# SSD decays of a hybrid decoder step: one minimum per chunk on VectorE, and the rest of the exponent added by ScalarE as a bias per head

## The chip, the cores and the metric

The kernel runs on one core of a Trainium2 chip. The metric is the device time of one execution in microseconds (us); the median of three runs stands for the kernel. Five engines of the core work from their own instruction queues, each strictly in order: PE (TensorE, matrix products), DVE (VectorE), ACT (ScalarE), POOL (GpSimd) and SP (which issues DMAs). They meet only at semaphores: an instruction waits until a counter that another engine raises has reached a value.

## The reference, cut to what matters

One inference step of a two-layer decoder: layer 0 is dilated attention, layer 1 a Mamba-2 SSD mixer. There are 512 prompt tokens and 8 sample sequences of 4 tokens. The change lies in the chunked scan of the SSD mixer, which treats 32 heads in 4 groups of 8 and the prompt in 4 chunks of 128 tokens:

```python
acs = jnp.cumsum(dt_t * a, axis=-1)                  # per head, within a chunk
seg = acs[..., :, None] - acs[..., None, :]
decay = jnp.exp(jnp.where(tri, seg, -jnp.inf))       # i >= j
cb = jnp.einsum('ncigs,ncjgs->ncgij', cc, bc)
wts = cb[:, :, :, None] * decay * dt_t[..., None, :]
y_diag = jnp.einsum('ncgeij,ncjgep->ncigep', wts, xc)
decay_end = jnp.exp(acs[..., -1:] - acs) * dt_t
states = jnp.einsum('ncjgs,ncgej,ncjgep->ncgeps', bc, decay_end, xc)
```

`a` is negative, so `acs` falls along a chunk, and `exp(acs_i - acs_j)` is at most 1 where it counts (i >= j). The kernel computes `decay * dt` at once, as the exponential of `acs_i - acs_j + log(dt_j)`, and keeps the exponent of the unused half (i < j) from growing by taking a minimum.

## The kernel before

The program runs in phases: a norm, the attention (more than half of the time), a merge, the SSD phase (from about 873 to 1292 us), and a last phase. PE multiplies in fp32 by three products of parts (high by high, low by high, high by low), so each weight tile needs a copy to the high part on ACT (`whi`) and a subtraction for the low part on DVE or POOL (`wlo`).

In the SSD phase PE works through 48 tiles of the projection (`project`, in four quarters per tile: slots), and between the slots all engines walk one common list, `SSD_EVENTS`. It is made of hand-written times (`SCAN`, for each group e from 0 to 3) and sorted once; every engine takes from it the items it has a part in, in that order. So the order on each engine is fixed by the list and does not depend on how long anything takes.

The items of a group that matter here, with k = 0 for the sample tokens and k = 1 to 4 for the chunks of the prompt:

- SG k: the decays. DVE fills `decay` (128 rows j by 8 heads by 128 columns i) from `bc`, in which a DMA has laid `acs` of the chunk along the free axis in all rows; ACT takes the exponential (`chunk_decays`), then also makes `chunk_decay` and `grown`, two exponentials of `bc`.
- `to_end`, the last column of the decays, 128 rows by 8 heads, is also made by ACT in SG k. POOL multiplies it with the rows of x in XE k (`x_end`), which PE needs for ST k (the states).
- WT k: DVE multiplies the decays with `cb`, in place; PE needs them for YD k.
- X k: PE turns x, and ACT copies it out of PSUM (`x_rows`). OF: PE multiplies the old sample state with C into the PSUM tile `held`; OC: ACT copies `held` to `state_rows`; OS: PE multiplies `state_rows` (8 matmuls of 128x32).
- YO k: PE multiplies the state with C, and DVE scales the product by `grown` into `tmp`. HN 0 to 7: PE makes the new sample states in PSUM, and DVE adds them to `h`.

The small products of PE share three PSUM banks in turn (`small`): before the n-th of them PE waits until the (n-3)-th has been read out. Two consequences are used below: the 5th product HN 4 cannot start before DVE has read out the bank three places earlier, and OS cannot start before ACT has done OC.

On ACT the list puts SG 2, X 2, SG 3 and OC of a group directly behind each other (in groups 1 to 3 with the copies of a projection tile among them or behind them). On DVE, SG 4 stands directly ahead of the scaling of YO 3.

Of the kernel before, what the change touches and what calls it, by code (L numbers as in the profile page):

```python
# [10 lines left out]
ALU = mybir.AluOpType  # L11
ACT = mybir.ActivationFunctionType
AX = mybir.AxisListType.X

P = 128
# [4 lines left out]
NS = NB * NT  # L20
TOK = SEQ + NS
HALF = TOK // 2
TT = SEQ // P + 1
# [1899 lines left out]
HG = 8  # L1923
NHEADS = NG * HG
# [9 lines left out]
LAST = TT - 1  # L1934
# [138 lines left out]
def ssd_phase(nc, uhi, ulo, ident, ring_w, proj, held_sb, early, w_in_dram, w_out, tables, params, states, y_dram, p_out, s_out_dram, scratch):  # L2073
# [9 lines left out]
    with ExitStack() as ctx:  # L2083
        m = Mem(nc, ctx, "sd")
# [7 lines left out]
        dta = m.sb("dta", [P, TT, NHEADS])  # L2092
        dt_log = m.sb("dt_log", [P, TT, NHEADS])
        acs = m.sb("acs", [P, TT, NHEADS])
        par = m.sb("par", [P, 2, XBC, PAR])
        conv = m.sb("conv", [P, 2, WIDE])
        tails = m.sb("tails", [P, 2, XBC, TAIL])
# [12 lines left out]
        bc = m.sb("bc", [P, 2, HG, P])  # L2110
        decay = m.sb("decay", [P, 2, HG, P])
        grown = m.sb("grown", [P, 2, 4, P])
        grown_s = m.sb("grown_s", [P, 4, NS])
        to_end = m.sb("to_end", [P, 2, HG])
# [40 lines left out]
        seg_ready, te_ready, decay_ready, grown_ready = s("seg_ready"), s("te_ready"), s("decay_ready"), s("grown_ready")  # L2155
# [355 lines left out]
        def _(act):  # L2511
# [81 lines left out]
            def chunk_decays(e, k):  # L2593
                n, c = 5 * e + k, CHUNKS[k]
                act.wait_ge(seg_ready, n + 1)
                if n >= 2:
                    act.wait_ge(x_end_ready, n - 1)
                act.activation(to_end[:, n % 2, :], decay[:, n % 2, :, P - 1], ACT.Exp).then_inc(te_ready, 1)
                act.wait_ge(te_ready, 4 * e + k)
                x = decay[:, n % 2].rearrange("p h i -> p (h i)")  # L2600
                act.activation(x, x, ACT.Exp).then_inc(decay_ready, 1)
                if c == 0:
                    act.sem_inc(grown_ready, 1)
                    return
                act.wait_ge(state_ready, 4 * e + k - 2)
                act.wait_ge(off_ready, 4 * e + (2 if k == 4 else 0))
                act.activation(chunk_decay[:, n % 2, :], bc[:, n % 2, :, P - 1], ACT.Exp)
                both(grown[:, n % 2], bc[:, n % 2]).then_inc(grown_ready, 1)
# [4 lines left out]
            for _, item, e in SSD_EVENTS:  # L2613
                what = item[0]
                k = item[1] if len(item) > 1 else None
# [28 lines left out]
                elif what == "AC":  # L2644
# [3 lines left out]
                    b = bank(item, e)  # L2648
# [38 lines left out]
                elif what == "X":  # L2687
                    n, r = 5 * e + k, ROWS[CHUNKS[k]]
# [5 lines left out]
                elif what == "XP":  # L2694
# [3 lines left out]
                    x = x_end[0:NS, (5 * e) % 2, :]  # L2698
# [14 lines left out]
                elif what == "FN":  # L2713
                    x = var[:, k * HALF:(k + 1) * HALF]
# [7 lines left out]
        def _(dve):  # L2722
# [62 lines left out]
            for _, item, e in SSD_EVENTS:  # L2785
                what = item[0]
                k = item[1] if len(item) > 1 else None
# [10 lines left out]
                elif what == "AC":  # L2798
                    dve.wait_ge(setup_act, 4)
                    dve.wait_ge(acs_ready, 1)  # L2800
                    dve.tensor_tensor(acs[:, 0:LAST, :], acs[:, 0:LAST, :], dt_log[:, 0:LAST, :], ALU.subtract)
                    dve.tensor_tensor(acs[0:NS, LAST, :], acs[0:NS, LAST, :], dt_log[0:NS, LAST, :], ALU.subtract) \
                        .then_inc(shifted, 1)
                elif what == "CB":
                    filled(dve, item, e)
# [17 lines left out]
                elif what == "SG":  # L2823
                    n, c = 5 * e + k, CHUNKS[k]
                    r = ROWS[c]
# [4 lines left out]
                    if n >= 2:  # L2830
                        dve.wait_ge(weights_ready, n - 1)
                        dve.wait_ge(diag_ready, n - 1)
                    for h in range(HG):
                        at = HG * e + h
                        if k == 0:
                            b = bc[0:NS, n % 2].rearrange("p h i -> p (h i)")[:, h * NS:(h + 1) * NS]
                        else:
                            b = bc[:, n % 2, h, :]
                        last = dve.tensor_scalar(decay[0:r, n % 2, h, 0:r], b, acs[0:r, c, at:at + 1],  # L2839
                                                 dt_log[0:r, c, at:at + 1], ALU.subtract, ALU.min)  # L2840
                    last.then_inc(seg_ready, 1)
                elif what == "TE":
                    n = 5 * e
# [9 lines left out]
                elif what == "WT":  # L2853
                    n, c = 5 * e + k, CHUNKS[k]
                    dve.wait_ge(decay_ready, n + 1)
                    if k == 0:
                        dve.wait_ge(cs_ready, e + 1)
                        x = decay[0:NS, n % 2, :, 0:NS]
                        dve.tensor_tensor(x, x, cb_s[:, :].unsqueeze(1).broadcast_to([NS, HG, NS]), ALU.mult) \
                            .then_inc(weights_ready, 1)  # L2860
                    else:
                        dve.wait_ge(cb_ready, e + 1)
                        x = decay[:, n % 2]
                        dve.tensor_tensor(x, x, cb[:, c, :].unsqueeze(1).broadcast_to([P, HG, P]), ALU.mult) \
                            .then_inc(weights_ready, 1)
# [4 lines left out]
                elif what == "YD":  # L2870
                    n, c = 5 * e + k, CHUNKS[k]
                    r = ROWS[c]
# [4 lines left out]
                    for j in range(4):  # L2877
                        at = 4 * e + j
                        last = dve.scalar_tensor_tensor(out=y[:, e % 2, j, span[c]], in0=xbc[:, e % 2, X_AT + j, span[c]],
                                                        scalar=d_col[:, at:at + 1], in1=bank(item, e)[:, j * r:(j + 1) * r],  # L2880
                                                        op0=ALU.mult, op1=ALU.add)
# [257 lines left out]
```

## Time and profile before

| | |
|---|---|
| median of 3 runs | 1358.43 us (1355.84, 1358.43, 1359.29) |
| the profiled execution | 1357.99 us, of which the span from first to last instruction is 1355.9 us |
| PE matmul busy | 1305.3 us (96% of the span) |
| DVE busy | 798.9 us (59%) |
| ACT busy | 631.0 us (47%) |
| POOL busy | 485.0 us (36%) |
| granted clock of PE, mean over the span | 0.991 |

Busy shares are means over stages with different limits. Where PE is nearly always busy, the time of a stage is PE's work plus PE's waits, and what an edit on another engine is worth is read from the rows that name PE as the one that waits. The granted clock is 1.00 at 2.4 GHz and 0.5 at 1.2 GHz; in a window a value between says for which share of it the lower level held.

### The profile page before, as it was taken

Reading aid. Unit: us, or ns where it says so; the run is one execution under the profiler, and the core shown is the slowest. Engines: PE = TensorE matmul, PEld = TensorE weight load, DVE = VectorE, ACT = ScalarE, POOL = GpSimd, SP = SyncE. Lnnn points to the kernel's source line nnn. Section 1 sums busy time; section 2 is a strip of 40 time slices with the busy share of each in tenths; the row PEclk is TensorE's granted clock in tenths of the full one; section 3 lists DMA queues with packets and bytes.
Section 4 is the critical chain, followed back from the end, with each engine's and each line's share of the span. In section 5 each row is a group of like instructions: output and inputs, shape, how many; then the busy total and the mean of one; then the engine's idle time right before and its main releaser. Section 6 shows DMA issues by size and latency. Waiting matters only on the chain. (4 is left out here: it accounts for less than half of the span.)

```text
span 1355.9 us, 29088 instructions
## 1 busy us (share of the span) xinstructions
PE 1305.3 (96%) x11346; PEld 1253.9 (92%) x11346; DVE 798.9 (59%) x1570; ACT 631.0 (47%) x1412; POOL 485.0 (36%) x414
## 2 busy tenths in 40 slices
PE   5999999999999999999999999899998999999997
PEld 4999999999999999999999999898997989979997
DVE  4445454553465444645445256576979879697464
ACT  4333342433333433333335264377576766765352
POOL 0555432455323553334642233003334343252031
PEclk9999999999999999999999999899999999999999
DMA  6484333663436643438533174333463735643351
GB/s 193 124 231 119 99 103 111 168 173 92 113 83 182 180 105 85 124 112 260 136 97 90 38 235 123 105 106 111 142 182 111 205 104 156 199 146 109 89 175 67
DMA packets 313544, 182.49 MB, mean 135 GB/s; under 512 B 75248, under 2 KB 302272, under 8 KB 313024
## 3 DMA queue, kind: packets, MB, share of 16 engines
q1 hardware_dynamic: 313408, 180.64, 46.6%
q8 instruction: 90, 1.47, 0.5%
q14 instruction: 46, 0.38, 0.1%
HBM read 155.01 MB, written 46.41 MB: 149 GB/s over the span
## 5 line engine op out<-in xcount | busy, mean ns | idle before, releaser
L1878 POOL TENSOR_TENSOR wlo<-w,whi 128x1024 fp32r<-128x1024 f32 x95 | 228.4, 2404 | 421.1 <-ACT whi L1518 421.1
L1355 PE MATMUL at_proj<-uhi,whi 128*128 128x272 f32 x1536 | 334.3, 299 | 2.5 <-PEq L3032 1.9
L1355 PE MATMUL at_proj<-uhi,wlo 128*128 128x272 f32 x1536 | 318.3, 289 | 0.0
L1355 PE MATMUL at_proj<-ulo,whi 128*128 128x272 f32 x1536 | 318.0, 288 | 0.0
L1518 ACT ACTIVATE whi<-w 128x1024 fp32r<-128x1024 f32 x95 | 100.7, 1060 | 333.1 <-PE at_proj L1355 306.2
L1355 PEld LDWEIGHTS at_proj<-uhi,whi 128*128 128x128 f32 x1536 | 239.8, 190 | 5.8 <-issue 2.2
L1355 PEld LDWEIGHTS at_proj<-ulo,whi 128*128 128x128 f32 x1536 | 242.3, 189 | 0.0
L1355 PEld LDWEIGHTS at_proj<-uhi,wlo 128*128 128x128 f32 x1536 | 241.1, 189 | 0.0
L2363 PE MATMUL kept<-uhi,whi 128*128 128x272 f32 (+1 forms) x744 | 163.4, 300 | 2.7 <-DVE wlo L2763 1.9
L2363 PE MATMUL kept<-uhi,wlo 128*128 128x272 f32 (+1 forms) x744 | 154.7, 289 | 0.0
L2363 PE MATMUL kept<-ulo,whi 128*128 128x272 f32 (+1 forms) x744 | 154.6, 288 | 0.0
L1665 DVE TENSOR_TENSOR at_straight<-at_proj,at_cos 128x544 f32<-128x544 f32 x60 | 43.3, 722 | 154.3 <-PE at_proj L1355 153.3
L2363 PEld LDWEIGHTS kept<-uhi,whi 128*128 128x128 f32 x744 | 118.5, 190 | 10.8 <-issue 5.2
L2363 PEld LDWEIGHTS kept<-ulo,whi 128*128 128x128 f32 x744 | 117.6, 189 | 0.0
L2363 PEld LDWEIGHTS kept<-uhi,wlo 128*128 128x128 f32 x744 | 117.0, 190 | 0.0
L2763 DVE TENSOR_TENSOR wlo<-w,whi 128x1024 fp32r<-128x1024 f32 x47 | 64.2, 1367 | 39.7 <-ACT whi L2516 39.7
L1529 ACT ACTIVATE at_probs<-at_probs,at_neg_top 128x256 f32<-128x256 f32 (+2 forms) x192 | 74.3, 388 | 1.5
L1691 DVE TENSOR_TENSOR at_probs<-at_small,at_masks 128x512 f32<-128x512 f32 (+1 forms) x32 | 15.7, 492 | 86.0 <-PE at_small L1397 47.4
L1913 POOL TENSOR_TENSOR at_q<-at_straight,at_crossed 128x512 f32<-128x512 f32 x48 | 62.8, 1308 | 0.0
L1536 ACT ACTIVATE at_probs_t<-at_small 128x512 f32<-128x512 f32 (+1 forms) x48 | 26.9, 561 | 71.0 <-PE at_small L1365 70.8
L2773 DVE SCALAR_TENSOR_TENSOR sd_conv<-raw,sd_par,sd_conv 128x568 f32<-128x568 f32 x72 | 59.4, 824 | 1.0
L2839 DVE TENSOR_SCALAR sd_decay<-sd_bc,sd_acs,sd_dt_log 128x128 f32<-128x128 f32 (+1 forms) x160 | 58.7, 436 | 0.3
(378 smaller groups left out, 2413.3 us busy)
## 6 DMA issues: line engine op xcount, KB each, us to landing
w<-in_attn_w_in_dram SPq DMA_DIRECT2D x88, 512.0 KB, 4.4
w<-in_ssd_w_in_dram SPq DMA_DIRECT2D x38, 512.0 KB, 4.4
sd_h<-in_state_ssm_dram SPq DMA_DIRECT2D x16, 512.0 KB, 6.8
sd_bc<-acs_p SPq DMA_DIRECT2D x16, 512.0 KB, 5.1
out_s_ssm_dram<-sd_h SPq DMA_DIRECT2D x16, 512.0 KB, 3.3
w<-in_ssd_w_out_dram SPq DMA_DIRECT2D x13, 512.0 KB, 3.7
at_k_cache<-in_cache_kv_w_dram SPq DMA_DIRECT2D x384, 16.0 KB, 2.8
at_v_cache<-in_cache_kv_w_dram SPq DMA_DIRECT2D x24, 256.0 KB, 3.9
```

The lines of the kernel that those rows point to most:

```text
L1355: last = pe.matmul(proj[:, r, h, 0:HALF], a[:, r, kk * P:(kk + 1) * P], b[:, kk, h * HALF:(h + 1) * HALF], start=(kk == 0 and a is whi and ...
L1518: act.activation(whi[:, t % PAIR], w[:, t % PAIR], ACT.Copy).then_inc(whi_ready, 1)
L1529: last = act.activation(x, x, ACT.Exp, bias=neg_top[:, w_, qt, h:h + 1], scale=SCALE, accum_out=den[:, w_, qt, h:h + 1])
L1536: act.activation(dst, src, ACT.Copy).then_inc(signal, 1)
L1665: dve.tensor_tensor(two(straight[:, :]), halves(x), two(cos[:, :]), ALU.mult).then_inc(turned_ready, 1)
L1691: last = dve.tensor_tensor(blocks(dst[:, 0:4 * cols], 4), blocks(b[:, 0:4 * cols], 4), masks[:, w_, 0:cols].unsqueeze(1).broadcast_to([P, ...
L1878: pool.tensor_tensor(wlo[:, r], w[:, r], whi[:, r].bitcast(F32), ALU.subtract).then_inc(wlo_ready, 1)
L1913: pool.tensor_tensor(dst, a, b, ALU.add).then_inc(qk_ready, 1)
L2363: last = pe.matmul(proj[:, r, h, 0:tokens.stop - tokens.start], a[:, r, kk * P:(kk + 1) * P], b[:, kk, tokens], start=(kk == 0 and a is wh ...
L2763: dve.tensor_tensor(wlo[:, r], w[:, r], whi[:, r].bitcast(F32), ALU.subtract).then_inc(wlo_ready, 1)
L2773: dve.scalar_tensor_tensor(out=x, in0=raw[:, n % 2, k:k + COMP], scalar=par[:, e % 2, t, NB * PRE + k:NB * PRE + k + 1], in1=x, op0=ALU.mu ...
L2839: last = dve.tensor_scalar(decay[0:r, n % 2, h, 0:r], b, acs[0:r, c, at:at + 1], dt_log[0:r, c, at:at + 1], ALU.subtract, ALU.min)
```

## The change

For each chunk item (SG k, k = 1 to 4, 16 in all) DVE no longer handles the heads one by one: one operation takes `min(bc, acs)` for all 8 heads, where `acs` is read with a stride of zero along the columns. The rest of the exponent, `log(dt) - acs`, is prepared once for all tokens (`acs_bias`), and ACT adds it as the bias of the exponential, a column of 128 values, so ACT now needs one exponential for each head. `to_end` is copied from the finished decays behind the exponentials, where it was computed from their input ahead of them; so it is signalled later, and WT k, which overwrites the decays, waits for it too. The sample item (k = 0) keeps its 8 operations on DVE, with minimum and sum in the other order.

```diff
@@ ACT, chunk_decays @@
-                act.activation(to_end[:, n % 2, :], decay[:, n % 2, :, P - 1], ACT.Exp).then_inc(te_ready, 1)
-                act.wait_ge(te_ready, 4 * e + k)
-                x = decay[:, n % 2].rearrange("p h i -> p (h i)")
-                act.activation(x, x, ACT.Exp).then_inc(decay_ready, 1)
+                for h in range(HG):
+                    at = HG * e + h
+                    x = decay[:, n % 2, h, :]
+                    last = act.activation(x, x, ACT.Exp, bias=acs_bias[:, c, at:at + 1])
+                last.then_inc(decay_ready, 1)
+                act.wait_ge(decay_ready, n + 1)
+                act.activation(to_end[:, n % 2, :], decay[:, n % 2, :, P - 1], ACT.Copy).then_inc(te_ready, 1)
@@ DVE, AC @@
-                    dve.tensor_tensor(acs[:, 0:LAST, :], acs[:, 0:LAST, :], dt_log[:, 0:LAST, :], ALU.subtract)
+                    dve.tensor_tensor(acs_bias[:, 0:LAST, :], dt_log[:, 0:LAST, :], acs[:, 0:LAST, :], ALU.subtract)
@@ DVE, SG @@
-                    for h in range(HG):
-                        at = HG * e + h
-                        if k == 0:
+                    if k == 0:
+                        for h in range(HG):
+                            at = HG * e + h
                             b = bc[0:NS, n % 2].rearrange("p h i -> p (h i)")[:, h * NS:(h + 1) * NS]
-                        else:
-                            b = bc[:, n % 2, h, :]
-                        last = dve.tensor_scalar(decay[0:r, n % 2, h, 0:r], b, acs[0:r, c, at:at + 1],
-                                                 dt_log[0:r, c, at:at + 1], ALU.subtract, ALU.min)
+                            last = dve.tensor_scalar(decay[0:r, n % 2, h, 0:r], b, acs[0:r, c, at:at + 1],
+                                                     acs_bias[0:r, c, at:at + 1], ALU.min, ALU.add)
+                    else:
+                        own_acs = acs[:, c, HG * e:HG * (e + 1)].unsqueeze(2).broadcast_to([P, HG, P])
+                        last = dve.tensor_tensor(decay[:, n % 2], bc[:, n % 2], own_acs, ALU.min)
                     last.then_inc(seg_ready, 1)
@@ DVE, WT @@
+                    if k:
+                        dve.wait_ge(te_ready, 4 * e + k)
```

The order on ACT in group 0, from the table load for SG 2 to the copy OC (`sd_state_rows`), before:

```order
L2598 ACT_TABLE_LOAD
L2598 ACTIVATE sd_to_end<-sd_decay 128x8
L2601 ACTIVATE sd_decay<-sd_decay 128x1024
L2607 ACTIVATE sd_chunk_decay<-sd_bc 128x8
L2577 ACTIVATE sd_grown<-sd_bc 64x512
L2578 ACTIVATE sd_grown<-sd_bc 64x512
L2693 ACTIVATE sd_x_rows<-sd_small 128x512
L2598 ACTIVATE sd_to_end<-sd_decay 128x8
L2601 ACTIVATE sd_decay<-sd_decay 128x1024
L2607 ACTIVATE sd_chunk_decay<-sd_bc 128x8
...
L2705 ACTIVATE sd_state_rows<-sd_held 128x512
```

The same place of the changed kernel:

```order
L2602 ACT_TABLE_LOAD
L2602 ACTIVATE sd_decay<-sd_decay,sd_acs_bias 128x128 x8
L2605 ACTIVATE sd_to_end<-sd_decay 128x8
L2611 ACTIVATE sd_chunk_decay<-sd_bc 128x8
L2578 ACTIVATE sd_grown<-sd_bc 64x512
L2579 ACTIVATE sd_grown<-sd_bc 64x512
L2697 ACTIVATE sd_x_rows<-sd_small 128x512
L2602 ACTIVATE sd_decay<-sd_decay,sd_acs_bias 128x128 x8
L2605 ACTIVATE sd_to_end<-sd_decay 128x8
L2611 ACTIVATE sd_chunk_decay<-sd_bc 128x8
...
L2709 ACTIVATE sd_state_rows<-sd_held 128x512
```

Ahead of the copy OC stand twice eight exponentials and a small copy, where twice a small and a large exponential stood.

The order on DVE in group 1, around SG 4 (`sd_tmp<-sd_small,sd_grown` is the scaling of YO 3, `sd_h` the sum of HN 3), before:

```order
L2879 SCALAR_TENSOR_TENSOR y<-xbc,sd_d_col,sd_small 128x128 x4
L2763 TENSOR_TENSOR wlo<-w,whi 128x1024
L2839 TENSOR_SCALAR sd_decay<-sd_bc,sd_acs,sd_dt_log 128x128 x8
L2896 TENSOR_TENSOR sd_tmp<-sd_small,sd_grown 128x512
L2773 SCALAR_TENSOR_TENSOR sd_conv<-raw,sd_par,sd_conv 128x568
L2918 TENSOR_TENSOR sd_h<-sd_h,sd_small 128x512
```

and in the changed kernel:

```order
L2886 SCALAR_TENSOR_TENSOR y<-xbc,sd_d_col,sd_small 128x128 x4
L2767 TENSOR_TENSOR wlo<-w,whi 128x1024
L2845 TENSOR_TENSOR sd_decay<-sd_bc,sd_acs 128x1024
L2903 TENSOR_TENSOR sd_tmp<-sd_small,sd_grown 128x512
L2777 SCALAR_TENSOR_TENSOR sd_conv<-raw,sd_par,sd_conv 128x568
L2925 TENSOR_TENSOR sd_h<-sd_h,sd_small 128x512
```

Eight operations have become one, and nothing has moved past anything else; PE, POOL and SP keep their instructions and their order.

## Rows read from the trace of the kernel before

**Rows 1.** PE's waits, 900 to 1290 us: total, times, longest (us).

```profile
PE sd_small L2469 <- ACT sd_state_rows L2705: 5.4, 4, 1.9
PE sd_small L2486 <- DVE sd_h L2918: 1.8, 2, 1.0
PE sd_small L2486 <- DVE sd_tmp L2896: 1.5, 1, 1.5
PE sd_small L2463 <- DVE sd_tmp L2896: 0.8, 1, 0.8
```

**Rows 2.** DVE by line and shape, 900 to 1290 us: busy us, mean ns.

```profile
L2839 DVE TENSOR_SCALAR sd_decay<-sd_bc,sd_acs,sd_dt_log 128x128 f32<-128x128 f32 x128 | 48.1, 445 | 0.3
```

**Rows 3.** The tile of the decays on DVE: min/median/max ns.

```profile
L2864 DVE TENSOR_TENSOR sd_decay<-sd_decay,sd_cb x16: 1202/1214/1655, 923.7 to 1229.4; 128x1024 f32<-128x1024 f32 x16
```

**Rows 4.** ACT in order of time: start, us; attention, exponentials with a bias column.

```profile
289.51 0.39 ACT L1529 ACTIVATE at_probs<-at_probs,at_neg_top 128x128 f32<-128x128 f32 x1
289.80 0.19 ACT L1529 ACTIVATION_READ_ACCUMULATOR at_probs<-at_probs,at_neg_top 128x1 f32 x1
```

**Rows 5.** ACT in order of time: merge, squares without a bias column.

```profile
823.04 0.29 ACT L486 ACTIVATE m_square<-m_rows 128x128 f32<-128x128 f32 x1
823.24 0.18 ACT L486 ACTIVATION_READ_ACCUMULATOR m_square<-m_rows 128x1 f32 x1
```

**Rows 6.** ACT in order of time, group 0, SG 2 to OC; idle before, releaser.

```profile
935.90 1.28 ACT L2598 ACT_TABLE_LOAD   x1
938.25 0.21 ACT L2598 ACTIVATE sd_to_end<-sd_decay 128x8 f32<-128x8 f32 x1 [1.06 <-DVE sd_decay L2839]
938.49 1.06 ACT L2601 ACTIVATE sd_decay<-sd_decay 128x1024 f32<-128x1024 f32 x1
939.46 0.20 ACT L2607 ACTIVATE sd_chunk_decay<-sd_bc 128x8 f32<-128x8 f32 x1
...
944.07 0.60 ACT L2705 ACTIVATE sd_state_rows<-sd_held 128x512 f32<-128x512 f32 x1
```

**Rows 7.** ACT in order of time: start of SG 2 in groups 1, 2 and 3.

```profile
1017.25 0.21 ACT L2598 ACTIVATE sd_to_end<-sd_decay 128x8 f32<-128x8 f32 x1
...
1101.85 0.21 ACT L2598 ACTIVATE sd_to_end<-sd_decay 128x8 f32<-128x8 f32 x1 [1.06 <-DVE sd_decay L2839]
...
1191.30 0.22 ACT L2598 ACTIVATE sd_to_end<-sd_decay 128x8 f32<-128x8 f32 x1
```

**Rows 8.** PE in order of time: OS of groups 0 and 2.

```profile
944.81 1.05 PE L2469 MATMUL sd_small<-early_sel,sd_state_rows 128*128 128x32 f32 x8 [1.20 <-ACT sd_state_rows L2705]
...
1108.40 1.05 PE L2469 MATMUL sd_small<-early_sel,sd_state_rows 128*128 128x32 f32 x8 [1.19 <-ACT sd_state_rows L2705]
```

**Rows 9.** Windows around OS, 20 us each: busy (instructions) by engine, PEclk, DMA.

```profile
940.00:960.00 20.00, 18.48 (x155) 16.58 (x154) 16.69 (x37) 12.38 (x26) 10.23 (x13) 1.00 0.31 87
...
1020.00:1040.00 20.00, 18.08 (x133) 16.53 (x132) 19.93 (x37) 13.82 (x26) 10.28 (x13) 0.91 0.29 86
...
1100.00:1120.00 20.00, 18.49 (x134) 15.91 (x134) 16.19 (x33) 11.73 (x19) 14.63 (x11) 0.91 0.36 100
...
1180.00:1200.00 20.00, 18.50 (x160) 15.71 (x159) 15.83 (x35) 16.11 (x27) 10.75 (x8) 1.00 0.69 212
```

**Rows 10.** DVE in order of time: SG 4 in groups 1 and 3.

```profile
1039.61 3.85 DVE L2839 TENSOR_SCALAR sd_decay<-sd_bc,sd_acs,sd_dt_log 128x128 f32<-128x128 f32 x8
...
1207.49 4.89 DVE L2839 TENSOR_SCALAR sd_decay<-sd_bc,sd_acs,sd_dt_log 128x128 f32<-128x128 f32 x8
1212.31 0.68 DVE L2896 TENSOR_TENSOR sd_tmp<-sd_small,sd_grown 128x512 f32<-128x512 f32 x1
```

**Rows 11.** PE in order of time: YO 3 of group 2, HN 4 of group 3.

```profile
1121.04 1.06 PE L2475 MATMUL sd_small<-xbc,sd_state 128*128 128x128 f32 x8
...
1215.82 0.50 PE L2486 MATMUL sd_small<-sd_b_parts,sd_x_parts 96*128 96x512 f32 x1 [1.03 <-DVE sd_h L2918]
```

**Rows 12.** DVE in order of time: scaling of YO 3, group 2.

```profile
1122.13 0.69 DVE L2896 TENSOR_TENSOR sd_tmp<-sd_small,sd_grown 128x512 f32<-128x512 f32 x1
```

More of the change, by code:

```diff
@@ L2094, in ssd_phase @@
         acs = m.sb("acs", [P, TT, NHEADS])
+        acs_bias = m.sb("acs_bias", [P, TT, NHEADS])
         par = m.sb("par", [P, 2, XBC, PAR])
@@ L2800, in _ @@
                     dve.wait_ge(acs_ready, 1)
-                    dve.tensor_tensor(acs[:, 0:LAST, :], acs[:, 0:LAST, :], dt_log[:, 0:LAST, :], ALU.subtract)
-                    dve.tensor_tensor(acs[0:NS, LAST, :], acs[0:NS, LAST, :], dt_log[0:NS, LAST, :], ALU.subtract) \
+                    dve.tensor_tensor(acs_bias[:, 0:LAST, :], dt_log[:, 0:LAST, :], acs[:, 0:LAST, :], ALU.subtract)
+                    dve.tensor_tensor(acs_bias[0:NS, LAST, :], dt_log[0:NS, LAST, :], acs[0:NS, LAST, :], ALU.subtract) \
                         .then_inc(shifted, 1)
```

## The prediction

> **What bounds the kernel now.** The page's engine shares come first: PE is busy for 96% of the span, the three others for 59% or less. So the time is PE's work plus PE's waits, and the change leaves PE's work alone. The next view is therefore that of PE's waits in the stretch of the SSD groups [rows 1]. The reader is to see two things there. The largest entry, 5.4 us in four waits, is OS waiting for the copy OC on ACT, once in each group. And three entries (1.8, 1.5 and 0.8 us, four waits) are small products that wait for a bank which DVE has not read out yet. No wait of PE there is for POOL, and none on the tiles' weight parts is as long as these. Then ACT in order of time between SG 2 and OC [rows 6, 7] and DVE in order of time around SG 4 [rows 10] tell why PE waits: OC stands behind two decay items on ACT, and the scaling of YO 3 stands behind SG 4 on DVE. All that the change can be worth lies at these two places; DVE's other savings fall where PE is waiting for nobody.
>
> **DVE's part.** The 128 operations of 128x128 take 48.1 us, 3.0 us for each of 16 items [rows 2]. The one operation that replaces eight has, like WT, two fp32 operands from SBUF, 128x1024, one of them broadcast; WT's median is 1.21 us, its least 1.20 and its most 1.66 [rows 3]. I take 1.21: 1.8 us less per item, 28.7 us in all. Reading a zero stride along the columns instead of across heads is not in the trace; the bounds 1.20 and 1.66 move nothing below, since even 1.66 saves 1.3 us in the mean.
>
> Here a page of the Trainium skill speaks against the change. VectorE: DVE Perf Modes, section Mode 2×_2P, says that fp32 tensor_scalar runs at twice the element rate because it uses both read ports for one tensor, and that tensor_tensor cannot. By that rule alone the eight would take half of 1.21 us, and each item would grow by 0.6 us. The row says 3.0 us for the eight: a duration per instruction outweighs the rate. The measurement decides for the sum; the rule stays as a rival with a small chance.
>
> What DVE's saving is worth: in groups 0 and 2 ACT had its table loaded and sat idle 1.06 us for DVE before SG 2 [rows 6, 7]. That goes: -2.1 us on ACT's way to OC. In groups 1 and 3 no idle time stands before SG 2, so nothing is gained there [rows 7]. SG 4: in group 1 it took 3.85 us, ending at 1043.5, and PE waited 1.5 us for the scaling behind it [rows 1, 10]; in group 3 it took 4.89 us and PE waited 0.8 and 1.0 us for what stands behind it [rows 1, 10, 11]. With 2.6 and 3.7 us less, and PE itself arriving later by what follows, these waits go: -3.3 us. In group 2 the remaining 0.8 us stay, because there the scaling began at 1122.13, as YO 3's matmuls ended (1121.04 + 1.06): it waited for PE, not for SG 4 [rows 11, 12].
>
> **ACT's part.** Before, from the start of `to_end` to the start of `chunk_decay`, an item takes 939.46 - 938.25 = 1.21 us [rows 6]. Now it takes eight exponentials of 128x128 with a bias column, a wait for their end and a copy of 8 columns. The nearest row is the attention's exponential of the same shape with a bias column: 0.39 us long, and the engine's next instruction starts 289.80 - 289.51 = 0.29 us after it [rows 4]. Eight: 7 x 0.29 + 0.39 = 2.42 us. The handover to the copy is 0.03 us (938.25 + 0.21 to 938.49) [rows 6]; the copy itself lies between 0 and its 0.21 us, and I take 0.10. Sum 2.55 us, against 1.21: **+1.34 us for each item.**
>
> Bounds: below, a square of the same shape without bias column starts its follower after 0.20 us [rows 5]; then the item costs 1.92 us, +0.71. Above, exponentials that do not overlap, 0.39 each: 3.25 us, +2.04. Both measured rows carry an accumulator readout, which the new ones lack. I take 0.29, since only that row has the bias column. The Trainium skill, ScalarE: Activation LUTs, section What ACT_TABLE_LOAD costs, puts about 93 ns on each [128,1] pointer operand; that is just what parts the two rows (0.20 and 0.29), so by it the price belongs to the bias and not to the exponential. By that rule the sum is the same, and it takes chance away from the lower bound.
>
> Two such items (SG 2 and SG 3) stand ahead of OC in each group: 8 x 1.34 = +10.7 us; less the 2.1 us of above, OC comes 8.6 us later over the four groups. PE waited for OC already in all four [rows 1], so nothing covers it: the 5.4 us become about 14.0. The other eight items (SG 1 and SG 4) also grow, by 10.7 us together. I cost them at nothing: SG 1 lies about a third of a group ahead of its use, SG 4's product is used by YO 4 and WT 4, later than the 2.6 to 3.7 us that DVE has given back there; without this cover it would be 1.34 us each.
>
> **What is signalled later.** `to_end` comes 2.4 us later after the start of an item. XE 2 also needs `x_rows`, which ACT copies behind SG 2, so POOL and behind it ST 2 are not held longer by this. WT 2 on DVE now waits for `te_ready`; behind it stand HN 1 and then the scaling of OS, for which DVE has to wait for PE anyway. Both at nothing. The rest (the AC operation into another tile, the sample item's two swapped operations) keeps counts and shapes: nothing.
>
> **PE's clock.** Two of the four stalls at OS were followed by the lower level: groups 1 and 2, where the window's granted clock is 0.91; groups 0 and 3 kept 1.00 [rows 9]. Groups 0 and 2 had the same wait, 1.20 and 1.19 us [rows 8], so it is near chance at that length. With waits of about 2.8 (groups 0 and 2), 4.6 and 3.8 us the lower level becomes likelier in groups 0 and 3. One fall costs 0.09 x 20 = 1.8 us. I count one more: +1.8; the bounds are 0 and +3.6.
>
> **Sum.** +8.6 - 3.3 + 1.8 = +7.1 us against the profiled execution's 1357.99 us (0.44 below the median of the runs): **1365.1 us.**
>
> **The rivals.**
> - *The exponentials are cheap (faster).* Place: SG 2 and SG 3 ahead of OC. If the eight with the copy take no longer than the 1.21 us that they replace, only DVE's gains are left: -2.1 - 3.3 = -5.4, 1352.6 us, and about 1350.8 if the shorter wait spares group 2's fall of the clock. For it: they are in-order instructions without accumulator readout. Against: [rows 4]. The point that decides: 8 x d = 5.4, d = 0.68 us per item, that is a start every 0.20 us. Below it the kernel gets faster, above it slower. Chance 0.08.
> - *It evens out.* Starts every 0.20 to 0.24 us, or a part of ACT's delay lands where PE would have waited for something else: the sum lies between +0.2 (0.20 us and no further fall) and +4, 1358 to 1362 us. Chance 0.27.
> - *No overlap at all*: 8 x 2.04 - 5.4 = +10.9, with two more falls +3.6: 1372.5 us. For it: a bias column might have to be fetched by every instruction before it starts; against: [rows 4] show the follower 0.10 us before the end. Chance 0.10.
> - *DVE loses its double rate.* By the rule above, as a mechanism of this kernel: each item 0.6 us longer on DVE, so no gain of 5.4, ACT waits 0.6 us more in groups 0 and 2 and PE as much behind SG 4 in groups 1 and 3: 10.7 + 2.4 = +13.1, 1371.1 us. [rows 2] speak against it. Chance 0.02.
>
> **How the numbers follow.** The forecast case (a start every 0.25 to 0.33 us, none to two more falls, 1361 to 1369 us) has 0.53. A change of 0.3%, 4.1 us, is about what this kernel's runs can tell from none: the borders are 1354.4 and 1362.5. Of the forecast case 0.46 lies above the border and 0.07 below; with the other slower cases 0.58 slower, with the even case 0.34 within, 0.08 faster. The range 1357 to 1371 leaves out the faster rival and the two dearest ones.
>
> **What the profile of the changed kernel would show.** The operation on the decays on DVE at 1.2 us, x16. On ACT the exponentials 0.29 us apart, `chunk_decay` 2.5 us after the first of them. PE's wait of OS for `sd_state_rows` at about 14 us in four, not 5.4. The waits for `sd_tmp` gone, one of about 0.8 us for `sd_h` in group 2 left. The lower clock in three or four of the stalls. The prediction is wrong if exponentials with a bias column start every 0.2 us or less, or if PE's wait at OS stays near 5 us although they do not.

## The result and the profile after

The changed kernel takes 1368.95 us (median of 4 runs, 1367.90 to 1376.78), the kernel before 1357.30 us in the 4 runs beside it: by the medians 11.65 us slower. The ratio, in which the run of 1376.78 us counts too, is 1.0099 with a 95% interval of 1.0078 to 1.0120, that is 10.6 to 16.3 us. The profiled execution took 1369.21 us, its span 1367.2 us, 11.3 us more than before. The page's busy shares:

```profile
PE 1307.8 (96%) x11346; PEld 1255.8 (92%) x11346; DVE 771.7 (56%) x1458; ACT 653.1 (48%) x1524; POOL 487.3 (36%) x414
```

DVE is relieved of 27.2 us, ACT has 22.1 us more, and PE has the same 11346 matmuls. On the two engines the change did about what it was counted to do (28.7 and 21.4 us). PE's waits in the SSD groups, 900 to 1300 us (total, times, longest), answer to [rows 1]:

```profile
PE sd_small L2470 <- ACT sd_state_rows L2709: 12.1, 4, 4.1
PE sd_small L2345 <- ACT sd_x_rows L2697: 2.4, 3, 1.1
PE sd_small L2487 <- DVE sd_h L2925: 1.4, 2, 0.8
PE kept L2364 <- DVE ulo L2800: 0.9, 2, 0.6
PE sd_small L2345 <- DVE sd_b_lo L2825: 0.8, 1, 0.8
PE sd_small L2345 <- DVE y L2886: 0.6, 1, 0.6
PE sd_small L2487 <- ACT sd_x_rows L2697: 0.5, 1, 0.5
```

Both waits for `sd_tmp` (2.3 us) are gone. The wait of OS has grown from 5.4 to 12.1 us, and two entries for `sd_x_rows`, the copy X 2 that ACT makes between SG 2 and SG 3, have grown to 2.9 us. Before, there was one:

```profile
PE sd_small L2344 <- ACT sd_x_rows L2693: 0.7, 2, 0.3
```

The wait for `sd_b_lo` is new.

The new operation on DVE and the exponentials on ACT, by tile (min/median/max ns):

```profile
L2845 DVE TENSOR_TENSOR sd_decay<-sd_bc,sd_acs x16: 1204/1220/2067, 910.8 to 1219.7; 128x1024 f32<-128x1024 f32 x16
L2602 ACT ACTIVATE sd_decay<-sd_decay,sd_acs_bias x128: 385/388/415, 912.7 to 1225.3; 128x128 f32<-128x128 f32 x128
```

ACT in order of time in group 0, from the table load to OC (start, us), the place of [rows 6]:

```profile
935.81 1.28 ACT L2602 ACT_TABLE_LOAD   x1
937.10 2.45 ACT L2602 ACTIVATE sd_decay<-sd_decay,sd_acs_bias 128x128 f32<-128x128 f32 x8
939.59 0.22 ACT L2605 ACTIVATE sd_to_end<-sd_decay 128x8 f32<-128x8 f32 x1
939.71 0.20 ACT L2611 ACTIVATE sd_chunk_decay<-sd_bc 128x8 f32<-128x8 f32 x1
...
941.72 2.45 ACT L2602 ACTIVATE sd_decay<-sd_decay,sd_acs_bias 128x128 f32<-128x128 f32 x8
...
945.86 0.60 ACT L2709 ACTIVATE sd_state_rows<-sd_held 128x512 f32<-128x512 f32 x1
```

The idle 1.06 us for DVE is gone: the exponentials begin as the table is loaded. Eight take 2.45 us, so they start (2.45 - 0.39)/7 = 0.29 us apart, and the item takes 939.71 - 937.10 = 2.61 us, against 1.21. OC starts 1.79 us later than in [rows 6].

PE in order of time: the first wait behind SG 1, the wait of TB (PE turns the tail rows, which ACT then copies) in group 0, and OS in groups 0, 2 and 3:

```profile
920.38 1.53 PE L2345 MATMUL sd_small<-ident,sd_h 128*128 128x128 f32 x12 [0.77 <-DVE sd_b_lo L2825]
941.74 0.62 PE L2345 MATMUL sd_small<-ident,sd_tails 128*27 128x128 f32 x4 [0.67 <-ACT sd_x_rows L2697]
946.61 1.25 PE L2470 MATMUL sd_small<-early_sel,sd_state_rows 128*128 128x32 f32 x8 [2.74 <-ACT sd_state_rows L2709]
...
1114.74 1.89 PE L2470 MATMUL sd_small<-early_sel,sd_state_rows 128*128 128x32 f32 x8 [2.59 <-ACT sd_state_rows L2709]
...
1208.55 1.05 PE L2470 MATMUL sd_small<-early_sel,sd_state_rows 128*128 128x32 f32 x8 [2.59 <-ACT sd_state_rows L2709]
```

Group 1's, the longest, was 4.1 us. The windows of 20 us around them (columns as in [rows 9]):

```profile
940.00:960.00 20.00, 16.60 (x122) 15.11 (x121) 10.97 (x22) 10.74 (x27) 8.77 (x10) 0.91 0.31 86
1020.00:1040.00 20.00, 15.40 (x98) 12.96 (x98) 16.36 (x22) 14.90 (x37) 8.62 (x10) 0.91 0.29 86
1100.00:1120.00 20.00, 16.75 (x112) 14.31 (x108) 11.78 (x17) 17.61 (x38) 9.03 (x8) 0.86 0.27 80
1120.00:1140.00 20.00, 19.19 (x147) 16.82 (x146) 16.20 (x36) 11.07 (x24) 12.92 (x12) 0.97 0.42 116
1200.00:1220.00 20.00, 16.35 (x119) 14.09 (x112) 11.96 (x24) 13.26 (x31) 11.46 (x9) 0.91 0.23 64
```

and, for the kernel before, the two of them that [rows 9] does not show:

```profile
1120.00:1140.00 20.00, 19.18 (x151) 17.63 (x150) 19.85 (x42) 12.57 (x22) 8.53 (x13) 1.00 0.39 120
1200.00:1220.00 20.00, 18.13 (x142) 15.72 (x141) 18.70 (x36) 9.96 (x15) 12.09 (x10) 1.00 0.29 79
```

All four stalls at OS are now followed by the lower level (1.2 GHz for part of the window). Before, groups 0 and 3 kept 1.00, and group 2 lost 0.09 of one window where it now loses 0.14 and 0.03 of two.

**Where the 11.3 us come in.** PE runs the same matmuls in the same order in both kernels, so the start of one and the same matmul in the two traces can be subtracted, and the steps of that difference say where time is lost:

| matmul of PE | before | after | difference | step |
|---|---|---|---|---|
| projection, ahead of the first wait | 920.03 | 918.94 | -1.09 | -1.09 |
| turn of `sd_h`, behind BS (`sd_b_lo`) | 920.54 | 920.38 | -0.16 | +0.93 |
| TB, group 0 (`sd_x_rows`) | 941.49 | 941.74 | +0.25 | +0.41 |
| OS, group 0 | 944.81 | 946.61 | +1.80 | +1.55 |
| projection behind it | 950.20 | 953.60 | +3.40 | +1.60 |
| projection, group 1 | 1020.23 | 1023.47 | +3.24 | -0.16 |
| OS, group 1 | 1026.14 | 1032.12 | +5.98 | +2.74 |
| projection behind it | 1035.22 | 1041.24 | +6.02 | +0.04 |
| HN product behind SG 4, group 1 | 1044.12 | 1048.71 | +4.59 | -1.43 |
| projection, group 2 | 1104.12 | 1108.71 | +4.59 | 0.00 |
| OS, group 2 | 1108.40 | 1114.74 | +6.34 | +1.75 |
| projection behind it | 1118.09 | 1125.93 | +7.84 | +1.50 |
| projection, group 3 | 1194.23 | 1202.13 | +7.90 | +0.06 |
| OS, group 3 | 1197.90 | 1208.55 | +10.65 | +2.75 |
| projection behind it | 1203.05 | 1215.24 | +12.19 | +1.54 |
| projection behind SG 4, group 3 | 1217.16 | 1228.34 | +11.18 | -1.01 |
| last turn of the program | 1347.23 | 1358.52 | +11.29 | +0.11 |

Waits for ACT up to OS: 0.41 + 1.55 + 2.74 + 1.75 + 2.75 = +9.2 (in groups 1 to 3 the OS row takes in the wait for `sd_x_rows` ahead of it). The lower clock behind OS: 1.60 + 0.04 + 1.50 + 1.54 = +4.7, which the windows confirm (0.09 x 20 = 1.8 in groups 0 and 3, nothing in group 1, 3.4 - 1.8 = 1.6 in group 2). BS: +0.9. DVE's gain at SG 4: -1.43 - 1.01 = -2.4. The first row's -1.1 lies ahead of the first changed chunk item (910.8): 0.6 of it is there at 840 us already, and the rest comes from where the clock stood low between 860 and 900 us, 0.83 in one window before, 0.91 in another after. The last step of +0.11 hides two that cancel: in the last phase the clock fell only in the kernel before (0.91 from 1280 to 1300 us; -1.51), and PE waits for DVE only in the changed one (1.50 us for `m_fm`; +1.61). All this compares one execution of each kernel, and where the clock falls differs between executions (last section).

### The profile page after: what moved, and what is told of

The parts are those of the page before. It is cut to its first block and busy times, and to the rows that moved or that the text cites. A ratio compares the mean times of both kernels' runs of the same rounds, so it can differ in the third digit from the quotient of the medians.

```text
span 1367.2 us, 29088 instructions
## 1 busy us (share of the span) xinstructions
PE 1307.8 (96%) x11346; PEld 1255.8 (92%) x11346; DVE 771.7 (56%) x1458; ACT 653.1 (48%) x1524; POOL 487.3 (36%) x414
## 5 line engine op out<-in xcount | busy, mean ns | idle before, releaser
L2959 POOL COPY raw<-sd_par 128x24 f32<-128x24 f32 x24 | 9.0, 377 | 130.6 <-ACT raw L2530 130.6
```

## The experiments

Each time is a median beside the kernel before on the same chip, with the ratio to it and its 95% interval.

**ACT with one exponential.** DVE's part of the change is kept; ACT again takes one exponential of 128x1024. It leaves out the bias (the part `log(dt) - acs` of the exponent).

```diff
-                for h in range(HG):
-                    at = HG * e + h
-                    x = decay[:, n % 2, h, :]
-                    last = act.activation(x, x, ACT.Exp, bias=acs_bias[:, c, at:at + 1])
-                last.then_inc(decay_ready, 1)
+                x = decay[:, n % 2].rearrange("p h i -> p (h i)")
+                act.activation(x, x, ACT.Exp).then_inc(decay_ready, 1)
```

> The changed kernel with one exponential of 128x1024 and no bias in place of the eight (it leaves out the bias, so the decays lack log(dt) - acs); to_end is still copied behind it. Theory (the eight exponentials ahead of the copy OC are the loss): OC's way is as short as before and DVE's gains are left, about 5 us faster than before, 1352 us; PE's wait for state_rows under 5.4 us, at most two falls of the clock among the groups. Rival (to_end and te_ready coming later are the loss): it stays at about 1369 us. Rival (the new DVE operation is the loss): also about 1369 us.

Measured: 1350.38 us against 1356.96, ratio 0.9953 (0.9940 to 0.9966), 6.6 us faster. PE's waits:

```profile
PE sd_small L2470 <- ACT sd_state_rows L2706: 4.4, 4, 2.1
PE sd_small L2487 <- DVE sd_h L2922: 1.4, 2, 0.8
```

No wait for `sd_tmp` or `sd_x_rows` is left, and of the windows around OS only group 1's is below 1.00. So DVE's part alone is a gain, and a late `to_end` and WT's extra wait, which this kernel keeps, do not undo it.

**ACT's part alone.** The other half: eight biased exponentials, but eight operations on DVE as well (the minimum is taken twice, so the values stay).

```diff
-                        last = dve.tensor_tensor(decay[:, n % 2], bc[:, n % 2], own_acs, ALU.min)
+                        for h in range(HG):
+                            at = HG * e + h
+                            last = dve.tensor_scalar(decay[:, n % 2, h, :], bc[:, n % 2, h, :], acs[:, c, at:at + 1],
+                                                     acs[:, c, at:at + 1], ALU.min, ALU.min)
```

> ACT's part alone: the eight exponentials with bias, and on DVE again eight operations of 128x128 (the minimum taken twice, so the same values and the same count and shape as before). Theory: OC 10.7 us later over the four groups and no gain on DVE, with three more falls of the clock 10.7 + 5 = about +16 us, 1373 us. Rival (the new DVE operation is the loss): as before, 1357 us. Rival (the clock alone): about +5 us, 1362 us.

Measured: 1373.27 us against 1356.96, 1.0116 (1.0098 to 1.0133), 16.3 us slower.

```profile
PE sd_small L2470 <- ACT sd_state_rows L2709: 12.0, 4, 4.1
PE sd_small L2345 <- ACT sd_x_rows L2697: 4.5, 3, 1.7
```

The waits behind SG 4 stay (`sd_tmp` 1.0 and 0.8 us), and those for ACT grow beyond the changed kernel's. The loss is ACT's. (16.3 - 6.6 = 9.7, not 11.65: the halves don't add exactly, and DVE's saves less beside ACT's than alone. The clock is part of that: alone, DVE's half also spares the fall in group 2.)

**The change for chunks 1 and 4 only**, which stand ahead of no copy that OS waits for; chunks 2 and 3 as before:

```diff
+                if k in (1, 4):
                     for h in range(HG):
                         at = HG * e + h
                         x = decay[:, n % 2, h, :]
                         last = act.activation(x, x, ACT.Exp, bias=acs_bias[:, c, at:at + 1])
...
+                else:
+                    act.activation(to_end[:, n % 2, :], decay[:, n % 2, :, P - 1], ACT.Exp).then_inc(te_ready, 1)
...
@@ DVE, SG @@
+                    elif k not in (1, 4):
+                        for h in range(HG):
+                            at = HG * e + h
+                            last = dve.tensor_scalar(decay[:, n % 2, h, :], bc[:, n % 2, h, :], acs[:, c, at:at + 1],
+                                                     acs_bias[:, c, at:at + 1], ALU.min, ALU.add)
```

> The change for the chunk items 1 and 4 only; 2 and 3, which stand ahead of OC, as before. Theory: PE's wait for state_rows stays at about 5.4 us in four, the waits behind SG 4 go (2.7 us), the clock falls twice as before: 1354 us, 3 us faster. Rival (eight exponentials cost wherever they stand): half of the loss, about 1363 us.

Measured: 1357.06 us against 1356.96, 0.9997 (0.9986 to 1.0008): no change. PE's waits and the window of group 0:

```profile
PE sd_small L2470 <- ACT sd_state_rows L2715: 5.3, 4, 1.9
PE sd_small L2345 <- DVE sd_b_lo L2831: 0.7, 1, 0.7
```
```profile
940.00:960.00 20.00, 18.82 (x146) 17.19 (x146) 14.97 (x26) 10.92 (x25) 9.94 (x13) 0.91 0.31 86
```

OS is back at its length before, so nothing of the loss at OS belongs to these items. The expected 3 us of gain did not come: what SG 4 gives back is there in the trace but not in the time. By the starts of PE's matmuls, SG 4 gives back 1.3 us in group 1 and 1.0 in group 3; SG 1's price takes 0.9 (0.7 of it the wait for `sd_b_lo`), and in this execution the clock fell behind OS of group 0 too, which took 1.5. Whether the clock does so in most executions, the medians don't tell.

**For chunks 2 and 3 only**, the same edit with `(2, 3)`:

> The change for the chunk items 2 and 3 only; 1 and 4 as before. Theory: the whole loss and no gain at SG 4: the changed kernel's 1369 us plus at most 2.7, so 1369 to 1372 us, PE's wait for state_rows at about 12 us. Rival (eight exponentials cost wherever they stand): half of the loss, about 1363 us.

Measured: 1369.30 us against 1356.96, 1.0094 (1.0080 to 1.0108): the whole loss.

```profile
PE sd_small L2470 <- ACT sd_state_rows L2715: 11.8, 4, 4.1
```

Together with the run before it this places the loss at the two items ahead of OC.

**Eight exponentials without the bias column.** Only the bias operand is taken off (its part of the exponent is left out):

```diff
-                    last = act.activation(x, x, ACT.Exp, bias=acs_bias[:, c, at:at + 1])
+                    last = act.activation(x, x, ACT.Exp)
```

> The changed kernel with the eight exponentials of 128x128, but without the bias column (so the decays lack log(dt) - acs). Theory of the step in the prediction (0.29 us from start to start, of which 0.09 is the bias column): they start every 0.20 us, an item costs about 0.7 us more than before instead of 1.35, and the time lies near 1357 us, between 1354 and 1361. Rival (the number of exponentials counts and the bias column nothing): 1369 us.

Measured: 1358.87 us against 1357.04, 1.0019 (1.0008 to 1.0030). By tile, ACT in order of time in group 0, and PE's wait:

```profile
L2602 ACT ACTIVATE sd_decay<-sd_decay x128: 292/294/325, 913.4 to 1212.3; 128x128 f32<-128x128 f32 x128
```
```profile
937.11 1.71 ACT L2602 ACTIVATE sd_decay<-sd_decay 128x128 f32<-128x128 f32 x8
...
938.98 0.20 ACT L2611 ACTIVATE sd_chunk_decay<-sd_bc 128x8 f32<-128x8 f32 x1
```
```profile
PE sd_small L2470 <- ACT sd_state_rows L2709: 9.0, 4, 3.4
```

Starts are (1.71 - 0.29)/7 = 0.20 us apart and the item takes 1.87 us, 0.66 more than before. That is the deciding point of the cheap rival (0.20 us and 0.68 us an item), and the time indeed comes out only 1.8 us above that before. So the column costs 0.74 us an item, 94 ns for each exponential, and most of the loss hangs on it. It does not decide the sign: without it the kernel is still the slower one, by an interval that leaves out 1, while one large exponential made it 6.6 us faster. The Trainium skill, ScalarE: Activation LUTs, section What ACT_TABLE_LOAD costs, puts about 93 ns on a [128,1] pointer operand; the two traces (294 and 388 ns) agree. The waits at OS of groups 0, 2 and 3 were 2.0, 1.8 and 1.8 us here, and behind them the clock stayed at 1.00 (this execution, 1356.80 us, is one of the fastest of the twelve).

**`to_end` made late, in the kernel before.** One exponential as before, but `to_end` copied behind it and WT waiting for it:

```diff
-                act.activation(to_end[:, n % 2, :], decay[:, n % 2, :, P - 1], ACT.Exp).then_inc(te_ready, 1)
-                act.wait_ge(te_ready, 4 * e + k)
                 x = decay[:, n % 2].rearrange("p h i -> p (h i)")
                 act.activation(x, x, ACT.Exp).then_inc(decay_ready, 1)
+                act.wait_ge(decay_ready, n + 1)
+                act.activation(to_end[:, n % 2, :], decay[:, n % 2, :, P - 1], ACT.Copy).then_inc(te_ready, 1)
...
@@ DVE, WT @@
+                    if k:
+                        dve.wait_ge(te_ready, 4 * e + k)
```

> The kernel before with one part of the change: to_end is copied behind the one large exponential and signalled there, and WT k waits for it; the eight operations on DVE and the one exponential on ACT stay. Theory (the later signal has cover): no change, 1356 to 1359 us. Rival (the later signal is a part of the loss): 3 us or more above, over 1360 us.

Measured: 1356.62 us against 1357.04, 0.9998 (0.9986 to 1.0011): the later signal costs nothing that the time shows. PE's wait at OS is 5.4 us as before. In group 2 it is 1.19 us again, but here the clock kept 1.00 behind it:

```profile
1100.00:1120.00 20.00, 18.49 (x148) 15.94 (x146) 17.16 (x40) 12.53 (x23) 14.64 (x14) 1.00 0.34 99
```

**OC ahead of SG 3.** If OC is late because SG 3 stands ahead of it, OC can be listed first; in the changed kernel and, as a control, in the one before:

```diff
-    (10.52, ("HS", 1)), (11, ("SG", 3)), (11, ("HN", 0)), (11, ("OF", 1)), (11, ("WT", 2)), (11.05, ("OC",)), (11.5, ("XE", 2)),
+    (10.52, ("HS", 1)), (10.9, ("OC",)), (11, ("SG", 3)), (11, ("HN", 0)), (11, ("OF", 1)), (11, ("WT", 2)), (11.5, ("XE", 2)),
```

> The changed kernel with one entry of the list moved: the copy OC stands ahead of SG 3 on ACT, not behind it. Theory (the loss is OC's place behind the two decay items): PE's wait for state_rows falls from 12.1 us to under 3, the falls of the clock among the groups from five windows to at most two, and the time from 1369 to about 1351 us; the wait for x_rows (2.4 us) stays. Rival (ACT is simply too busy, the delay shows up elsewhere): at most 4 us less than 1369.

> The kernel before with the same entry moved: OC ahead of SG 3. Theory: PE's 5.4 us for state_rows go, and the two falls of the clock behind them (3.6 us): about 1349 us. Rival (something else is late next at OS): 1354 to 1357 us.

Measured: 1360.38 us against 1357.04, 1.0024 (1.0016 to 1.0033), and for the kernel before 1357.67, 1.0005 (0.9994 to 1.0016). PE's waits with the change, and then without it:

```profile
PE sd_small L2487 <- ACT sd_tail_rows L2687: 3.8, 3, 1.4
PE sd_small L2476 <- ACT sd_tail_rows L2687: 2.4, 1, 2.4
PE sd_small L2345 <- ACT sd_x_rows L2697: 2.4, 3, 1.1
```
```profile
PE sd_small L2486 <- DVE sd_h L2918: 3.2, 2, 2.2
PE sd_small L2486 <- DVE sd_tmp L2896: 2.0, 1, 2.0
```

In both, the wait for `sd_state_rows` is gone: OC's place on ACT was its cause, and with the change 8.3 us of the 11.65 come back. But both expectations of a kernel faster than before missed. With the change, the next copy behind SG 3 (`sd_tail_rows`, TB's) is now the late one, 6.2 us in four (in the profiled execution, at 1365.24 us the slowest of the twelve). Without it, PE arrives earlier at products that DVE has not read out: its waits for `sd_h` and `sd_tmp` grow from 4.1 to 9.3 us.

**Two operations on DVE.** A way to DVE's gain without ACT's loss: minimum and sum as two operations of 128x1024. ACT's part and WT are again those of the kernel before, which the cut does not show.

```diff
-                        last = dve.tensor_tensor(decay[:, n % 2], bc[:, n % 2], own_acs, ALU.min)
...
+                        dve.tensor_tensor(x, bc[:, n % 2], own_acs, ALU.min).then_inc(two_step, 1)
+                        dve.wait_ge(two_step, 4 * e + k)
+                        last = dve.tensor_tensor(x, x, own_bias, ALU.add)
```

> The DVE half of the change made without loading ACT: for a chunk DVE takes the minimum in one 128x1024 operation and adds log(dt) - acs in a second one; ACT's part and to_end are those of the kernel before. Theory (DVE's saving is worth the waits behind SG 4 and ACT's idle time before SG 2, ACT's eight exponentials are the whole loss): 2.45 us per item on DVE against 3.0 before, so a part of the 2.7 us at SG 4 and most of the 2.1 us ahead of OC: 1353 us, between 1351 and 1357. Rival (two passes on DVE are no better than eight small operations): 1357 us or above.

Measured: 1357.70 us against 1357.45, 1.0004 (0.9993 to 1.0014): no change, and the expected 1353 us missed. DVE by line and shape, 900 to 1290 us (columns as in [rows 2]):

```profile
L2847 DVE TENSOR_TENSOR sd_decay<-sd_decay,sd_acs_bias 128x1024 f32<-128x1024 f32 x16 | 25.7, 1608 | 0.5
L2845 DVE TENSOR_TENSOR sd_decay<-sd_bc,sd_acs 128x1024 f32<-128x1024 f32 x16 | 21.0, 1315 | 0.3
```

In the mean the two take 1.32 and 1.61 us, 2.92 in place of the 3.0 of [rows 2]: next to nothing is saved. The expectation had set 2.45, the sum of two typical lengths (the medians here are 1.22 and 1.25), against a mean. PE's waits behind SG 4 only go from 1.5 and 0.8 to 1.3 and 0.6 us, and its wait at OS stays (5.6 us).

**SG 3 behind TB.** SG 3 listed behind the copy of TB, and WT 3 behind ST 2, so that no exponential of SG 3 stands ahead of a copy that PE needs soon; in the changed kernel, the one before, and the one with two operations on DVE:

```diff
-    (10.52, ("HS", 1)), (11, ("SG", 3)), (11, ("HN", 0)), (11, ("OF", 1)), (11, ("WT", 2)), (11.05, ("OC",)), (11.5, ("XE", 2)),
-    (11.51, ("HS", 2)), (12, ("HN", 1)), (12, ("HS", 3)), (12, ("TB",)), (12.51, ("BN", 0)), (13, ("OS",)), (13, ("YA", 0)),
-    (13, ("WT", 3)), (13.5, ("YO", 2)), (13.5, ("HN", 2)), (13.51, ("HS", 4)), (14.52, ("HD", 0)), (15, ("ST", 2)), (15.01, ("X", 3)),
+    (10.52, ("HS", 1)), (11, ("HN", 0)), (11, ("OF", 1)), (11, ("WT", 2)), (11.05, ("OC",)), (11.5, ("XE", 2)),
+    (11.51, ("HS", 2)), (12, ("HN", 1)), (12, ("HS", 3)), (12, ("TB",)), (12.51, ("BN", 0)), (12.6, ("SG", 3)), (13, ("OS",)), (13, ("YA", 0)),
+    (13.5, ("YO", 2)), (13.5, ("HN", 2)), (13.51, ("HS", 4)), (14.52, ("HD", 0)), (15, ("ST", 2)), (15.005, ("WT", 3)), (15.01, ("X", 3)),
```

> The changed kernel with SG 3 moved behind the copies OC and TB (the tail rows) in the list, and WT 3 moved behind ST 2. In the run with OC alone moved ahead, PE waited for the next copy behind SG 3 (tail_rows, 6.2 us). Theory (what stands behind the eight exponentials on ACT and is wanted by PE is the loss): neither state_rows nor tail_rows is waited for by more than 2 us together, and the time falls to 1350 to 1355 us. Rival (ACT is too busy, each move only shows the next one): 1358 us or above.

> The kernel before with the same two entries moved. With OC alone moved ahead its 5.4 us of waits for ACT came back as waits for DVE (sd_h and sd_tmp, 9 us against 4.1). Theory (with ACT out of the way DVE is late next): the waits for state_rows go, those for DVE stay at 5 us or more, 1351 to 1357 us. Rival (ACT's place was all): 1349 us or less.

> The two operations on DVE, ACT's part of before, and the two entries moved: both causes at once. Theory: the fastest of all, 1346 to 1351 us, with PE's waits in the stretch of the groups at 7 us or less (12.4 before). Rival (the gains do not add up): 1353 us or above.

Measured: 1369.84 (1.0096, 1.0082 to 1.0110), 1375.47 (1.0137, 1.0121 to 1.0153) and 1373.72 us (1.0129, 1.0113 to 1.0145), each against 1357.45. All three expectations missed. In the first, the waits for `sd_state_rows` and `sd_tail_rows` are gone, but DVE in group 0 shows what takes their place, and POOL what that waits for:

```profile
947.42 0.69 DVE L2903 TENSOR_TENSOR sd_tmp<-sd_small,sd_grown 128x512 f32<-128x512 f32 x1 [3.95 <-POOL y L3005]
```
```profile
946.41 0.21 POOL L2959 COPY raw<-sd_par 128x24 f32<-128x24 f32 x1 [2.11 <-ACT raw L2530]
```

ACT's `raw` copy now stands behind SG 3, POOL waits for it, and DVE waits for POOL before it can scale YO 2, whose bank PE needs. PE then waits 4.3 us for `sd_tmp`, 3.0 for `sd_state` and 2.3 for POOL's `sd_z`; its waits for `sd_x_rows` are 5.8 us in six, where the changed kernel had 2.9. With the kernel before the wait for `sd_tmp` is 8.0 us in four, with two operations on DVE 8.4; in group 0 of both, DVE waits 4.38 us for POOL in the same place. No version of the full computation that was tried beats the kernel before by more than the noise.

## Why the prediction was near, and which term was off

The direction and the mechanism held; the time is 3.9 us above the forecast, inside its range. The sum was +7.1; the medians give +11.65 and the table of PE's starts +11.3, term by term:

- **ACT ahead of OC: +8.6 predicted, +9.2 measured.** Shown by four runs: chunks 2 and 3 alone bring the whole loss, chunks 1 and 4 none, ACT's part alone more than the loss, OC listed first takes most of it away. The item takes 2.61 us, not 2.55 (eight in 2.45, 0.04 to the copy, and 0.12 from its start to the next), and 8 x 0.06 = 0.5 is nearly all of the difference. By group, 2 x 1.34 - 1.06 = 1.6 was due in groups 0 and 2 and 2.7 in groups 1 and 3; 2.0, 1.75, 2.7 and 2.75 came. What the forecast had wrong is where PE would meet it: not all at OS, since X 2's copy stands behind SG 2 and holds back TB and HN 1 first. Hence 12.1 us at OS, not 14.0, and 2.9 at `sd_x_rows`.
- **DVE's waits behind SG 4: -3.3 predicted, -2.4 measured.** Group 1 gave 1.4 of its 1.5. Group 3 gave 1.0 of 1.8. There DVE now comes early and meets another engine:

```profile
1223.48 0.69 DVE L2903 TENSOR_TENSOR sd_tmp<-sd_small,sd_grown 128x512 f32<-128x512 f32 x1 [2.57 <-POOL y L3005]
```

  In the row, the scaling of YO 3 waits 2.57 us for POOL, which still reads the tile that it writes; so 0.64 us of the wait for `sd_h` stay (1.03 before). The forecast asked what DVE's freed time would release, but not what the scaling needs besides DVE.
- **SG 1 at nothing: +0.9 measured.** Behind SG 1 on ACT the raw copies and, further on, `sd_b_hi` follow, and DVE makes `sd_b_lo` from it for PE. ACT from the start of SG 1 to the raw copy, before and then with the change:

```profile
913.75 0.22 ACT L2598 ACTIVATE sd_to_end<-sd_decay 128x8 f32<-128x8 f32 x1
...
914.96 0.38 ACT L2526 ACTIVATE raw<-kept 128x272 f32<-128x272 f32 x1
```
```profile
912.68 2.46 ACT L2602 ACTIVATE sd_decay<-sd_decay,sd_acs_bias 128x128 f32<-128x128 f32 x8
...
915.34 0.40 ACT L2527 ACTIVATE raw<-kept 128x272 f32<-128x272 f32 x1
```

  It was 914.96 - 913.75 = 1.21 us and is 915.34 - 912.68 = 2.66; PE waits 0.77 us. "About a third of a group ahead of its use" was said of the decays; the work queued behind them on ACT was not looked at. For SG 4 the nothing held.
- **PE's clock: +1.8 predicted, +4.7 measured**, and above the upper bound of 3.6. This is the mis-sized term. One new fall was counted; there were two (groups 0 and 3: 1.60 and 1.54 us), and in group 2, where the clock had fallen already, it stayed low for longer (1.50 us), which the bounds did not allow for. The 4.7 is that of one pair of executions.
- **Ahead of the groups, -1.1:** a difference between these two executions and no part of the change; by luck it brought the time nearer to the forecast.

8.6 + 0.6 - 3.3 + 0.9 + 0.9 + 1.8 + 2.9 - 1.1 gives 11.3, so nothing is left over. `to_end` and WT's wait at nothing was right, and the deciding point of 0.20 us was near (+1.8 us there). The rule on fp32 rates (the Trainium skill, VectorE: DVE Perf Modes, section Mode 2×_2P) was rightly left as a rival: one operation of 1.3 us in the mean replaced 3.0, and the eight never took less than 2.1.

## What to carry to other kernels

On an engine with an in-order queue, price an edit by what is queued behind it: 1.4 us more per item cost PE 0.9 us in all for the eight items behind which the next copies had time, and all of it for the eight behind which a copy for PE followed within two items. Splitting one large operation into eight with a per-instruction operand has two prices, the starts (here 0.66 us an item) and the operand (0.74 us). Here the first alone used up DVE's gain (6.6 us faster became 1.8 us slower), and the second made the rest of the loss. And when PE waits at one place of a tuned list, moving that place shows the next: both moves that were tried removed the wait that they aimed at, and neither brought the kernel below its start.

## What the runs showed of the hardware that was not expected

- A stall's price is not its length alone. In the changed kernel, stalls of 2.6 to 4.1 us at OS were all followed by the lower clock, for 1.5 to 1.6 us of extra time where it was new. Before, 1.20 us kept 1.00 and 1.19 us fell, and in the run with `to_end` late the same 1.19 us in the same group kept it; without the bias column 2.0 and twice 1.8 us kept it. What decides between these stays open.
- A bias column costs an exponential of 128x128 94 ns, in its length (388 against 294 ns) and in the distance of starts (0.29 against 0.20 us) alike, also without an accumulator readout.
- The 128x1024 minimum with a broadcast column takes 1.22 us in the median but up to 2.07, and the eight small operations before took 2.12 to 4.89 us an item. Their length goes with POOL's work: in the kernel before, the seven items during which POOL ran nothing took 2.12 to 2.14 us, and the nine during which it ran for 1.1 to 3.7 us took 2.9 to 4.9. Two of them as windows (columns as in [rows 9]; POOL is the fifth pair of numbers):

```profile
1102.33:1104.45 2.12, 2.12 (x21) 1.68 (x13) 2.12 (x10) 2.08 (x5) 0.00 (x0) 1.00 0.00 0
1207.49:1212.38 4.89, 4.72 (x37) 4.31 (x35) 4.89 (x9) 1.88 (x2) 3.71 (x4) 1.00 0.83 217
```

  So the 3.0 us of the prediction are a mean of two different cases, and DVE's gain is largest where POOL is busy, as at SG 4. There the one operation keeps to 1.23 us or less, and POOL's instructions beside it are the longer ones: its addition into `y` at SG 4 of group 1 takes 3.27 us, where it took 2.14. That the two engines hold each other up is not shown by a run of its own.
